# First conditioning in two halves by features, and a first projection that begins with four of eight contraction blocks

## The edit

The front loads are cut by features: a front half (features 0 to 511 of shift and of scale, 4 MB) that is loaded and summed in `opening` as before, two blocks of rows at a time into the four strips, and a back half that is loaded behind it, among the chunks of `w_in`, into memory that is free so far, and that is summed in `project`. The turns take two matmuls each in place of one. The first three column groups of the projection are laid out as three front chunks (blocks 0 to 3) and then three back chunks (blocks 4 to 7). TensorE does the front chunks of groups 0, 1 and 2, with the back sums ahead of the front chunks of groups 1 and 2 and the back turns inside the latter, and then the back chunks in order. `front_sums`, `front_turns` and `front_vector` are helpers for both halves.

```diff
@@ -74,8 +74,8 @@
 SPAN = 2 * CW
 KH = KC // 2
 IN1 = [[(3 * CW + SPAN * i, SPAN)] for i in range(4)] + [[(11 * CW, CW)]] + [[(CW * i, CW)] for i in range(3)]
-FRONTW = MODW
-OPENED, BEHIND = 1, 6
+FRONTW = MODW // 2
+OPENED, BEHIND, HALVED = 1, 6, 3
 SEATS = ((0, P), (P, 3 * P))
 IN2 = [[(1024, 128), (1408, 256), (1952, 128)], [(2080, 512)], [(1152, 256)], [(1664, 256)], [(1920, 128)],
        [(0, 512)], [(512, 512)]]
@@ -412,7 +412,10 @@
                 plan.append([((slice(0, 1), slice(0, MODW)), a[:, k:k + 1, MODW * group:MODW * group + MODW])])
                 shape.append((1, MODW))
 
-        for columns in IN1:
+        for k0, few in ((0, IN1[0:HALVED]), (KH, IN1[0:HALVED])):
+            for (c0, w), in few:
+                add(rows(d["w_in"][0]), k0, KH, c0, w)
+        for columns in IN1[HALVED:]:
             add_columns(rows(d["w_in"][0]), columns)
         add_rows(rows(d["w_ada"][0]), 1)
         add_rows(rows(d["w_ada"][0]), 2)
@@ -598,19 +601,18 @@
...
+        self.front_back = [self.over(f"front_back{x}", [P, KH, FRONTW], t) for x, t in enumerate((self.moe_more[0], self.b1_qk))]
+        self.back_in = [self.ctx.enter_context(nc.semaphore(f"back_in{k}")) for k in range(KC)]
-            line = self.sb("front_line", [P, 512], ctx=ctx, side="right")
-            w_front = rows(self.dram["w_ada"][0])
+            w_front = rows(self.dram["w_ada"][0])[:, :, 0:2 * FRONTW].rearrange("p k (a h b) -> p k h a b", a=2, h=2)
@@ -625,8 +627,13 @@
                 for k in range(KC):
                     if k == BEHIND:
                         self.refill(sp, OPENED)
-                    sp.dma_start(front[:, k, :], w_front[:, k, 0:FRONTW]).then_inc(front_in[k], 16)
-                self.refill(sp, SLOTS - OPENED)
+                    sp.dma_start(front[:, k, :].rearrange("p (a b) -> p a b", a=2), w_front[:, k, 0, :, :]).then_inc(front_in[k], 16)
+                for k in range(KC):
+                    if k % KH == 0:
+                        self.refill(sp, 1)
+                    sp.dma_start(self.front_back[k // KH][:, k % KH, :].rearrange("p (a b) -> p a b", a=2), w_front[:, k, 1, :, :])\
+                        .then_inc(self.back_in[k], 16)
+                self.refill(sp, 1)
                 self.load(sp, self.tables[:, early:], self.dram["tables"][:, early:])
                 self.load(sp, self.res[:, :, S:2 * S], self.dram["ctx"])
 
@@ -663,19 +670,13 @@
                                         rstd.unsqueeze(1).to_broadcast([P, KC, S]), ALU.mult)
                 for x in range(OPENED):
                     self.split_low(dve, bufs, 0, x, x + 1)
-                dve.wait_ge(front_summed.sem, front_summed.at(1))
-                nc.vector.tensor_copy(line[:, :], sums).then_inc(line_taken.sem, line_taken.one())
-                dve.wait_ge(front_turned.sem, front_turned.at(1))
-                nc.vector.tensor_tensor(self.mod[:, 0:2, :, 0].rearrange("p i c -> p (i c)"), turned, self.vec(bias)[:, 0:16],
-                                        ALU.add).then_inc(self.dve_ready.sem, self.dve_ready.one())
-                dve.wait_ge(self.dve_ready.sem, self.dve_ready.at(1))
-                nc.vector.scalar_tensor_tensor(self.amp[:, :], self.mod[:, 1, :, 0], 1.0, self.vec(gain), ALU.add, ALU.mult)
+                self.front_vector(dve, self.bank[0], 0, bias, gain)
 
             @block.tensor
             def _(pe):
                 pe.wait_ge(conds_ready.sem, conds_ready.at(1))
-                for k in range(KC):
-                    if k == 3:
+                for k in range(0, KC, 2):
+                    if k == 4:
                         pe.wait_ge(tables_in.sem, 16)
                         for q in range(KC):
                             if q % 4 == 0:
@@ -683,18 +684,44 @@
                             mm = nc.tensor.matmul(total, self.tab("ones")[:, 0:P], self.h[:, q, S:2 * S],
                                                   start=(q == 0), stop=(q == KC - 1))
                         mm.then_inc(row_summed.sem, row_summed.one())
-                    if k >= 3:
+                    if k >= 4:
                         self.keep_warm(self.bank[1], 1, 512)
-                    pe.wait_ge(front_in[k], 16)
-                    for g in range(4):
-                        mm = nc.tensor.matmul(sums[32 * g:32 * g + 32, :], self.cond[:, k, :], front[:, k, 512 * g:512 * g + 512],
-                                              start=(k == 0), stop=(k == KC - 1), skip_group_check=True)
-                mm.then_inc(front_summed.sem, front_summed.one())
+                    self.front_sums(pe, k, [front[:, k + x, :] for x in range(2)], front_in, self.bank[0])
                 self.keep_warm(self.bank[1], 1, 256)
-                pe.wait_ge(line_taken.sem, line_taken.at(1))
-                for j in range(4):
-                    mm = nc.tensor.matmul(by_tile[:, j, :], line[:, P * j:P * j + P], self.tab("pick")[:, 0:8:2], start=True, stop=True)
-                mm.then_inc(front_turned.sem, front_turned.one())
+                self.front_turns(pe, self.bank[7])
+
+    def front_sums(self, pe, k, weights, landed, bank):
+
+        for x, w in enumerate(weights):
+            pe.wait_ge(landed[k + x], 16)
+            for g in range(2):
+                at = 64 * x + 32 * g
+                mm = self.nc.tensor.matmul(bank[at:at + 32, :], self.cond[:, k + x, :], w[:, 512 * g:512 * g + 512],
+                                           start=(k == 0), stop=(k == KC - 2), skip_group_check=True)
+        if k == KC - 2:
+            mm.then_inc(self.front_summed.sem, self.front_summed.one())
+
+    def front_turns(self, pe, bank):
+
+        pe.wait_ge(self.line_taken.sem, self.line_taken.at(1))
+        for j in range(4):
+            for x in range(2):
+                mm = self.nc.tensor.matmul(bank[:, 2 * j:2 * j + 2], self.line[:, P * j:P * j + P],
+                                           self.tab("pick")[:, 4 * x:4 * x + 4:2], start=(x == 0), stop=(x == 1))
+        mm.then_inc(self.front_turned.sem, self.front_turned.one())
+
+    def front_vector(self, dve, bank, half, bias, gain):
+
+        nc, own = self.nc, slice(KH * half, KH * half + KH)
+        dve.wait_ge(self.front_summed.sem, self.front_summed.at(1))
+        nc.vector.tensor_copy(self.line[:, :], bank[:, :]).then_inc(self.line_taken.sem, self.line_taken.one())
+        dve.wait_ge(self.front_turned.sem, self.front_turned.at(1))
+        nc.vector.tensor_tensor(self.mod[:, 0:2, own, 0], self.bank[7][:, 0:8].rearrange("p (c i) -> p i c", i=2),
+                                self.vec(bias)[:, 0:16].rearrange("p (i c) -> p i c", i=2)[:, :, own], ALU.add)\
+            .then_inc(self.dve_step.sem, self.dve_step.one())
+        dve.wait_ge(self.dve_step.sem, self.dve_step.count)
+        nc.vector.scalar_tensor_tensor(self.amp[:, own], self.mod[:, 1, own, 0], 1.0, self.vec(gain)[:, own], ALU.add, ALU.mult)\
+            .then_inc(self.factors_ready.sem, self.factors_ready.one())
 
     def rms_modulate(self, gain, shift, scale, ahead):
 
@@ -765,16 +792,17 @@
                                          x[0][:, k:k + 2, :].bitcast(F32), ALU.subtract)\
                 .then_inc(self.xlo_ready.sem, self.xlo_ready.one())
 
-    def project(self, layout, width, tok, feat, clear=None, constants=None, head=None, norms=None, bufs=None, opened=0, kept=None):
+    def project(self, layout, width, tok, feat, clear=None, constants=None, head=None, norms=None, bufs=None, opened=0, kept=None, back=None):
 
 
         nc = self.nc
-        chunks, kept_at = len(layout), self.n_loaded + 16
+        chunks, kept_at, early = len(layout), self.n_loaded + 16, HALVED + 1 if back else 2
         ends = [k0 + kn == KC for k0, kn, _ in layout]
         n = self.plan_use([len(outs) if end else 1 for (_, _, outs), end in zip(layout, ends)], opened=opened)
-        first_out, ready_at, ready = [], [], 0
+        first_out, ready_at, ready, group_of, seats = [], [], 0, {}, 0
         for (k0, kn, outs), end in zip(layout, ends):
-            first_out.append(len(ready_at))
+            first_out.append(group_of.setdefault(id(outs), seats))
+            seats += 0 if k0 else len(outs)
             ready_at += [ready + j + 1 for j in range(len(outs))] if end else []
             ready += len(outs) if end else 1
 
@@ -801,10 +829,32 @@
 
             @block.tensor
             def _(pe):
+                def entry(i, between=None):
+                    k0, kn, outs = layout[i]
+                    pe.wait_ge(self.lo_ready.sem, self.lo_ready.at(i + 1 - opened))
+                    for j, out in enumerate(outs):
+                        g = first_out[i] + j
+                        if k0 == 0 and g >= 8:
+                            pe.wait_ge(self.sums_taken.sem, self.sums_taken.at(g - 7))
+                        if between and j == 1:
+                            between()
+                        for k in range(k0, k0 + kn):
```

(55 more changed lines are left out.)

## The computation

```python
def hybrid_layer(x, c, norm1_g, w_ada, b_ada, w_in, conv_w, ...):
    b, s, d = x.shape
    mod = (jax.nn.silu(c) @ w_ada + b_ada).reshape(b, N_MOD, 1, d)
    shift1, scale1, gate1, shift2, scale2, gate2 = (mod[:, i] for i in range(N_MOD))

    h = rms_norm(x, norm1_g) * (1 + scale1) + shift1
    proj = h @ w_in
```

## Baseline

| | before |
|---|---|
| time, median of 3 runs | 2384.63 us (2383.96 to 2391.26) |
| the profiled execution | 2383.15 us, span 2381.4 us |
| PE busy | 2247.4 us, 94% of the span |
| DVE, ACT, POOL busy | 957.0, 660.5, 114.9 us |
| 0 to 12 us: PE busy, DMA | 0.65 us, 317 GB/s |
| 12 to 24 us: PE busy, DMA | 10.62 us, 414 GB/s |
| 24 to 35 us: PE busy, DMA | 8.84 us, 402 GB/s |
| factors of the first conditioning done | 34.77 us |
| first instructions of the next stage | 35.11 us |

### One profiled run, no edit

One profiled execution on the slowest core, in us unless ns is written; L12 is line 12 of the kernel. 1 busy time (PEld: TensorE's weight loads), 2 busy tenths in 40 slices (PEclk: granted clock), 3 DMA queues, 4 the chain that ended last, 5 costly groups with the idle time before them and its releaser, 6 DMA issues. The chain is left out here.

```text
span 2381.4 us, 32659 instructions
## 1 busy us (share of the span) xinstructions
PE 2247.4 (94%) x13332; PEld 1426.6 (60%) x13332; DVE 957.0 (40%) x1734; ACT 660.5 (28%) x1062; POOL 114.9 (5%) x136
## 2 busy tenths in 40 slices
PE   7998999999999999999989988999999999889998
PEld 4866444434344444444447554778888878458997
DVE  3355322221122212221236665654344454666664
ACT  3343211101111111110133544342222253454433
POOL 0100000000000000000000041200000110111001
PEclk9999999999999999999999998999999999999999
DMA  9577799999999999999995444232332324445652
GB/s 344 146 295 280 300 418 421 420 418 421 420 417 421 421 418 422 419 421 418 421 362 192 142 142 144 77 98 73 113 106 67 119 80 146 149 153 142 179 178 86
DMA packets 229492, 619.68 MB, mean 260 GB/s; under 512 B 12096, under 2 KB 156480, under 8 KB 170848
## 3 DMA queue, kind: packets, MB, share of 16 engines
q1 hardware_dynamic: 229344, 617.60, 68.5%
HBM read 614.41 MB, written 1.05 MB: 258 GB/s over the span
## 5 line engine op out<-in xcount | busy, mean ns | idle before, releaser
L2235 PE MATMUL banks<-moe_ring,moe_x 128*64 128x512 f32 (+1 forms) x1296 | 234.1, 595 | 28.8 <-DMA moe_ring<-in_w_mlp 28.7
L2875 PE MATMUL banks<-ff_xhi,ff_whi 128*128 128x512 f32 (+1 forms) x704 | 237.7, 338 | 7.9 <-DVE ff_xlo L2771 7.3
L2875 PE MATMUL banks<-ff_xhi,ff_wlo 128*128 128x512 f32 (+1 forms) x704 | 236.6, 336 | 0.0
L2875 PE MATMUL banks<-ff_xlo,ff_whi 128*128 128x512 f32 (+1 forms) x704 | 236.6, 336 | 0.0
L2235 PE MATMUL banks<-ring,moe_x 128*64 128x512 f32 (+1 forms) x1248 | 220.2, 595 | 0.7 <-DMA ring<-in_w_mlp 0.6
L577 DVE TENSOR_TENSOR ff_wlo<-ring,ff_whi 128x2048 fp32r<-128x2048 f32 (+2 forms) x72 | 152.0, 2112 | 97.3 <-ACT ff_whi L568 94.9
L2479 DVE SCALAR_TENSOR_TENSOR res<-banks,mod,res 128x256 f32<-128x256 f32 x136 | 59.5, 479 | 303.3 <-PE banks L2256 293.1
L2235 PEld LDWEIGHTS banks<-moe_ring,moe_x 128*64 128x64 f32 (+1 forms) x1296 | 74.5, 126 | 177.7 <-issue 176.9
L568 ACT CAST ff_whi<-ring 128x2048 fp32r<-128x2048 f32 (+2 forms) x72 | 126.7, 1760 | 124.8 <-PE banks L2907 118.3
L2235 PEld LDWEIGHTS banks<-ring,moe_x 128*64 128x64 f32 (+1 forms) x1248 | 67.0, 126 | 143.0 <-issue 142.9
L2875 PEld LDWEIGHTS banks<-ff_xhi,ff_whi 128*128 128x128 f32 x704 | 133.6, 190 | 25.4 <-DVE ff_xlo L2771 7.9
(11 more groups left out here) (479 smaller groups left out, 3738.5 us busy)
## 6 DMA issues: line engine op xcount, KB each, us to landing
moe_ring<-in_w_mlp SPq DMA_DIRECT2D x194, 1024.0 KB, 13.4
ring<-in_w_mlp SPq DMA_DIRECT2D x188, 1024.0 KB, 11.6
ring<-in_w_ada SPq DMA_DIRECT2D x64, 1024.0 KB, 5.0
ring<-in_w_ffn_in SPq DMA_DIRECT2D x88, 512.0 KB, 5.2
ring<-in_w_in SPq DMA_DIRECT2D x60, 512.0 KB, 4.8
ring<-in_w_out SPq DMA_DIRECT2D x24, 512.0 KB, 4.5
ring<-in_w_ffn_out SPq DMA_DIRECT2D x32, 384.0 KB, 3.2
moe_ring<-in_vecs SPq DMA_DIRECT2D x21, 512.0 KB, 15.5
```

The costliest lines, as they stand in the source:

```text
L2235: mm = nc.tensor.matmul(u_bank[o][c:c + n_cols, :], x[:, kk, c:c + n_cols], piece(i, 2 * kk + m)[:, 512 * o:512 * o + 512], start=False, s ...
L2875: mm = nc.tensor.matmul(bank[:, 0:width], w[:, k, :], xp[:, k, :], start=(k == 0 and term == 0), stop=(k == KC - 1 and term == 2))
```

## A guess before measuring

The load of the first conditioning was taken to bound the start, and TensorE, never pausing, the projection. A cost of 6 us less a gain of 2.6 gave about 3.4 us later: 2387.5 us, 2382 to 2393 in 8 of 10 cases.

## Timing with the edit

The kernel needs nearly the same time, 0.3% more.

The changed kernel takes 2392.07 us (median of 19 runs, 2388.31 to 2399.87); the kernel before, in runs beside them, 2384.39 us (19 runs). The ratio is 1.003, with a 95% interval of 1.0023 to 1.0037: slower by some 7.7 us. The profiled execution after has a span of 2390.1 us, with PE busy for 2252.0 us.

What follows compares the result with a forecast made beforehand.

Steps and rivals of the forecast that it cites:

- TensorE never pauses in the projection, so what is put among the products is paid in full.: Projection: TensorE is 20.00 of 20.00 us busy from 50 to 70, so work put among its products moves the end.
- The second half's cost, about 6 us: Among the projection's products: front matmuls 4.2 us, turns 1.0 us and a wait of about 0.7 us before the back blocks.
- The stage ends for all engines only when SyncE has issued its last transfer.: Opening: SyncE's issues hold the stage's end; before the change it was blocked until 29.8 and ended at 31.7.
- The factors, forecast near 26 us: Opening: with half of 8 MB to land before them, the first factors should be ready near 26 us.
- The stage's end near 32.5, the first product 2.6 us earlier.: Opening: same bytes in shorter pieces; stage ends near 32.5, not near 27, and the first product comes about 2.6 us earlier.
- Sum: 3.4 us later, the rest of the kernel unchanged.: Whole kernel: cost 6 less gain 2.6, about 3.4 us later (0.14%), carried to the end; nothing else should move.
- The strongest other side: SyncE isn't blocked, the stage ends near 26.5, 2382 us.: Opening: fewer bytes ahead leave SyncE unblocked; 8.6 us gain against 6 of cost gives 2382 us; no separate chance given.
- The rival of the clock, 2392 us.: Before the barrier TensorE idles some 6 us; the clock stays low longer under the products, about 2392; no separate chance given.

## Review

### Why the prediction was right in kind and its sum too small

The main cause of the 7.7 us: the second half of the first conditioning, which used to be summed while its weights were still landing, now stands in the middle of a projection in which TensorE makes one product after the other. The stretch from the first product to the last bank copied out grew by 6.9 us (74.93 us against 68.02), and 6.6 us of it can be read between the products' starts. With the second half still loaded, but its sums, their copy and its turns left out, that stretch took 68.03 us and the kernel 2385.43 us, no slower than the kernel before beside it (2385.33). Against the 6.9 us stood a gain that hardly came: the stage of the projection began 1.0 us earlier, and its first product came 0.45 us earlier.

The direction was right. The forecast was 2387.5 us and the kernel took 2392.07, inside the range of 2382 to 2393 but near its upper end. It became slower by 7.7 us where the sum had 3.4, a ratio of 1.0032 by the medians, just above the 0.3% that the forecast took as most likely. The stated 2387.5 is also only 2.9 us above the 2384.63 measured before, not 3.4.

Point by point:

- *TensorE never pauses in the projection, so what is put among the products is paid in full.* Right. The granted clock is 1.00 from 50 to 110 us in both, TensorE is busy but for the one wait, and the order of the chunks alone cost nothing: with that order in the kernel before, the stage took 72.01 us against 71.99 and the kernel 2385.8 against 2385.33.
- *The second half's cost, about 6 us* (sums 4.2, turns 1.0, a wait of 0.7). A little small. From the starts of the products around them the sums take 4.1 and the wait 0.7, but the turns 1.8: the changed code makes eight small matmuls in place of four (sixteen and eight in the trace, which has two records for each), since the sums of the even and of the odd row blocks stand in different strips and are added in the turn, and I had priced the old ones. That is 6.6; the other 0.3 lies in the first product, which took 0.99 us to the next in place of 0.63, with the granted clock at 0.50 from 35 to 39 us (0.57 before).
- *The stage ends for all engines only when SyncE has issued its last transfer.* Right, and it is the reason why half the load brought so little. The factors, forecast near 26 us, were done at 28.55 us and SyncE at 33.41; so that miss cost nothing here. With its last four issues moved behind the stage's end, in the same order, the stage began at 29.3, and the last copy came 4.83 us earlier.
- *The stage's end near 32.5, the first product 2.6 us earlier.* This is the step that failed: a term of the sum that was too large by 2.1 us. I assumed that the same bytes would be issued in the same time, though in shorter pieces. The last issue ended at 33.41 in place of 31.70. With nothing but the shorter pieces in the kernel before, it ended at 33.56 and the load ran at 387 GB/s in place of 402, so that edit is enough to explain it: pieces of 2 KB in place of 8 KB, and twice as many front transfers. Which of the two counts was not tried. Before the change, after it and with the shorter pieces alone, some 12 MB had been moved when the last issue ended, so it is the rate that made it late. The Trainium skill, on its page Perfetto Trace Analysis, in the section DMA Optimizations, says that small transfers (it puts them below 2 KB) carry an overhead each and that going from 2 KB to 4 or 8 KB can raise the throughput by much. The trace agrees in direction, but the size here is 4%. A further 0.5 us went into the filler matmuls between the stage's start and the first product (4.47 us from their start to the first product, 3.95 before).
- *Sum: 3.4 us later, the rest of the kernel unchanged.* The projection ended 6.46 us later, 2.1 of the missing 3.1 us from the gain and 0.9 from the cost. The kernel is 7.7 us slower by the medians. The other 1.2 us lies behind the projection, where the code is the same. From the last copy to the end of the span the profiles have 2274.3 us before and 2276.5 after, and 2274.1 to 2279.2 in the five experiments. It goes with the granted clock: the time short of full clock in that stretch (length times one less the clock, in stretches of 10 us) sums to 26.1 us before and 28.4 after, to 26.2 in the experiment that took 2274.1, and to 32.2 and 35.5 in the two that took 2279.2. What lowered the clock there is not shown.
- *The strongest other side: SyncE isn't blocked, the stage ends near 26.5, 2382 us.* It did not come, and would not have been enough: with SyncE out of the way the stage ended at 29.3, since VectorE splits the first weight chunk until 25.6 before it can copy the sums, and the turns took 2.31 us there (1.95 in the changed kernel). The first product came 5.3 us earlier than before and the kernel took 2388.35 us. Only with the back half's sums and turns left out as well did it end faster than before, at 2381.39 us against 2385.08.
- *The rival of the clock, 2392 us.* The time is the rival's, the reason is not. TensorE idled for 6.0 us and the clock fell earlier (0.73 from 24 to 35 us, then 0.50), but the fill ahead of the first product took only 0.5 us longer and the first product itself some 0.4. Under the products behind it the clock was 0.98 from 39 to 50 us and 1.00 from there. With the second half's sums and turns left out TensorE idled as long (6.07 us, clock 0.64 and then 0.70), and the kernel was not slower than before. That the measured time is this rival's is luck, but for what the clock took of the last 1.2 us.

What stays open: how much of the last 1.2 us comes with the change, and why the filler matmuls at the start of the stage took 4.47 us in two kernels (one with 6.0 us of idle time ahead, one with 0.8), 3.2 to 4.0 in four others and 2.25 in one.

### What to carry to other kernels

Before work is cut in two so that the next stage can start on the first half, ask where the second half will run: under a load it was hidden, among the products of a full TensorE it was paid in full. And look at what ends the stage: an engine that only issues transfers holds up the barrier too. Here, moving four issues that nothing in the stage waited for behind it brought 4.8 us at the last copy. When a load is cut by features rather than by rows, its contiguous pieces shrink, and both its rate and the time that the issuing engine sits blocked have to be priced again.

### What the runs showed of the hardware

A granted clock near the lower of its two levels (1.2 GHz, a reading of 0.50) right after a barrier costs as much as a small piece of work. In the kernel before, TensorE was busy for 8.84 of the 11 us from 24 to 35, the clock was 0.57 from 35 to 39, and the first product came 3.95 us after the filler began. With nothing but the front load in short pieces, TensorE was busy for 11.00 of these 11 us, the clock stayed at 1.00 (2.4 GHz) from 35 to 39, and the first product came 2.25 us after the filler began. So a stage that began 2.4 us later had its first product only 0.66 us later, though 0.57 us of wait behind it took part of that back. What kept the clock up was not tried by itself, and the busy time ahead doesn't order the runs: in the changed kernel TensorE was busy for 3.09 us from 24 to 35 and the clock was 0.50 from 35 to 39; without the back half's sums and turns these were 3.51 us and 0.70.

The time of the whole kernel goes with its mean granted clock. In 25 runs of the kernel before, those at 0.984 took 2388.0 to 2391.2 us and those at 0.990 took 2381.5 and 2382.5 us. This spread is larger than the forecast effect, so the effect has to be read inside the stage that was changed.

How long SyncE is held in an issue differs much within one opening: in the kernel before, two issues of the weight ring took 0.96 us at 5.83 us, early in the opening, and six of the same kind, from 13.45 us on, with more loads ahead of them, took 16.33 us.
